# Order of weight and scratch loads, PSUM banks and semaphore waits in the MLP of a two-layer denoising backbone

## The diff under test

Four edits, all in the MLP. The prompt tiles R of the first quad write PSUM banks 4 to 7 instead of 0 to 3. For quads 1 to 7, SyncE issues the block loads BP, B11, B21 and T2 ahead of the two weight loads instead of behind them. In the first product P4 waits, as P3 does, for VectorE's C22 addition and no longer for the copy of P7's result. At the start of the second product TensorE waits for all stored results of the last pair at once, where before it waited for B22, and for the rest only ahead of P2.

```diff
     if g == QUADS - 1:
         return j % 6 if ph == 0 else 2 + j % 4
-    if ph == "R":
-        return j // 2 + (4 if g else 0)
-    return j if ph in ("P1", "P6", "P5", "P3") else 4 + j
+    return 4 + j // 2 if ph == "R" else j if ph in ("P1", "P6", "P5", "P3") else 4 + j
@@ block.sync
                 for g in range(1, QUADS):
                     last = g == QUADS - 1
-                    sp.wait_ge(da_sum.sem, da_sum.at(l, 4 * g))
-                    load_rows(g, 1)
-                    sp.wait_ge(da_op.sem, da_op.at(l, d_made_a(g - 1, "S1")))
-                    load_rows(g, 0)
                     if not last:
                         load_b(g, "BP")
                     load_b(g, "B11")
                     load_b(g, "B21")
                     if not last:
                         load_b(g, "T2")
+                    sp.wait_ge(da_sum.sem, da_sum.at(l, 4 * g))
+                    load_rows(g, 1)
+                    sp.wait_ge(da_op.sem, da_op.at(l, d_made_a(g - 1, "S1")))
+                    load_rows(g, 0)
                     for name in ("BP", "B12") if last else ("T3", "T1", "T4"):
                         load_b(g, name)
                     load_b(g, "B22")
@@ block.tensor, u_product
                         start = False
-                        if ph != "P3":
-                            pe.wait_ge(u_kept.sem, u_kept.at(l, 3 * p + {"P6": 1, "P5": 3, "P4": 2}[ph]))
+                        if ph in ("P6", "P5"):
+                            pe.wait_ge(u_kept.sem, u_kept.at(l, 3 * p + {"P6": 1, "P5": 3}[ph]))
                         else:
                             pe.wait_ge(u_read.sem, u_read.at(l, u_read_at(p, "C22")))
@@ block.tensor, second product
-                pe.wait_ge(h_made.sem, h_made.at(l, out_at(PAIRS - 1, "B22")))
+                pe.wait_ge(h_made.sem, h_made.at(l, len(OUTS)))
                 for g in range(QUADS - 1):
                     for ph, j in D_TILES:
                         pe.wait_ge(d_evac.sem, d_evac.at(l, d_bank_free(g, ph, j)))
-                        if (g, ph, j) == (0, "P2", 0):
-                            pe.wait_ge(h_made.sem, h_made.at(l, len(OUTS)))
```

## The program it belongs to

```python
def _layer(x, cond, pl, lambda_init, rope=None, ctx_kv=None):
    ...
    x = _layer_norm(DEEPNORM_ALPHA * x + g1 * y, pl['ln1_g'], pl['ln1_b'])
    h = x * (1 + sc2) + sh2
    m = jnp.square(jax.nn.relu(h @ pl['w_mlp1'])) @ pl['w_mlp2']   # 1024 -> 4096 -> 1024
    x = _layer_norm(DEEPNORM_ALPHA * x + g2 * m, pl['ln2_g'], pl['ln2_b'])
```

## The kernel as it stood

| | before |
|---|---|
| median of 3 runs | 3707.0 us (3703.26 to 3708.24) |
| profiled execution: time, span | 3707.0 us, 3705.0 us |
| granted TensorE clock, mean | 0.953 |
| TensorE busy | 3322.2 us (90% of the span) |
| GpSimd / VectorE / ScalarE busy | 1734.5 / 2034.1 / 1502.0 us |
| chain of waits, one steady quad: R, then the seven products | 11.51 us, 38.11 us |
| TensorE busy in the window 3367.88 to 3417.50 (one quad) | 49.62 of 49.62 us |
| chain of waits, period of a steady pair (3068.52 to 3094.16) | 25.64 us |
| median from issue to landing: 1024 KB of weights; the second 512 KB part of a block | 5.2 us; 5.0 us |
| data moved in the window 3318.26 to 3367.88 | 234 GB/s |

### Its profile

How to read it: one execution, slowest core, us unless ns; L and a number is a source line. 1 busy time by engine, 2 the same in 40 slices (tenths; PEclk the granted TensorE clock), 3 DMA queues, 4 the chain that set the end, 5 groups by cost and what they waited for, 6 DMA issues and landing times. The chain is left out here.

```text
span 3705.0 us, 47123 instructions
## 1 busy us (share of the span) xinstructions
PE 3322.2 (90%) x17666; PEld 2775.3 (75%) x17666; DVE 2034.1 (55%) x2855; ACT 1502.0 (41%) x2636; POOL 1734.5 (47%) x1170
## 2 busy tenths in 40 slices
PE   7898997898679998999988999788895999989997
PEld 4676875787568887888867677677774888878886
DVE  3147555875845543455552774487666545444456
ACT  3212154773555554211152113367525555531114
POOL 3336554201356564655464474530025565565542
PEclk8999999999889999999999999899997999999998
DMA  8577548513146567666317664664212565676651
GB/s 278 215 237 223 189 136 205 127 68 94 46 146 208 197 213 270 243 211 216 114 51 250 221 206 158 191 136 123 72 46 90 200 215 202 230 283 223 206 171 57
DMA packets 407016, 645.32 MB, mean 174 GB/s; under 512 B 23927, under 2 KB 237157, under 8 KB 405510
## 3 DMA queue, kind: packets, MB, share of 16 engines
q1 hardware_dynamic: 333314, 489.48, 40.8%
q10 hardware_dynamic: 73476, 152.83, 12.1%
HBM read 413.89 MB, written 219.94 MB: 171 GB/s over the span
## 5 line engine op out<-in xcount | busy, mean ns | idle before, releaser
L3271 DVE SCALAR_TENSOR_TENSOR XT<-PS,ADA,XT 128x512 f32<-128x512 f32 (+1 forms) x552 | 375.0, 688 | 386.5 <-PE PS L1915 237.3
L1116 POOL TENSOR_TENSOR RH<-RAW,ONE 128x512 fp32r<-128x512 f32 x144 | 154.6, 1094 | 448.5 <-PE PS L1385 233.0
L1385 PE MATMUL PS<-HH,RH 128*128 128x512 f32 (+1 forms) x1208 | 281.0, 377 | 22.2 <-issue 13.6
L1336 POOL TENSOR_TENSOR DAA<-DW,DAA 128x1024 fp32r<-128x1024 f32 x64 | 152.9, 2398 | 282.9 <-ACT DAA L2585 282.9
L1385 PEld LDWEIGHTS PS<-HH,RH 128*128 128x128 f32 x1208 | 210.2, 199 | 97.0 <-issue 64.6
L1270 POOL TENSOR_TENSOR UOA<-UW,UOA 128x512 fp32r<-128x512 f32 x128 | 164.7, 1307 | 202.5 <-ACT UOA L2567 198.8
L1385 PE MATMUL PS<-HL,RH 128*128 128x512 f32 (+1 forms) x1208 | 258.7, 357 | 0.0
L1385 PE MATMUL PS<-HH,RL 128*128 128x512 f32 (+1 forms) x1208 | 254.8, 353 | 0.0
L3081 DVE TENSOR_REDUCE STAT<-PS 128x1 f32<-128x1280 f32 (+1 forms) x160 | 203.6, 1276 | 79.9 <-PE PS L1729 76.9
L1270 POOL TENSOR_TENSOR UOS<-TSS,UOS 128x512 fp32r<-128x512 f32 x128 | 166.3, 1299 | 141.7 <-ACT UOS L2567 139.3
L1385 PEld LDWEIGHTS PS<-HL,RH 128*128 128x128 f32 x1208 | 206.9, 193 | 33.2
(11 more groups left out here) (338 smaller groups left out, 8239.7 us busy)
## 6 DMA issues: line engine op xcount, KB each, us to landing
hidden_scratch<-UNIT SPq DMA_DIRECT2D x136, 512.0 KB, 3.2
HH<-hidden_scratch SPq DMA_DIRECT2D x122, 512.0 KB, 4.1
HL<-hidden_scratch SPq DMA_DIRECT2D x122, 512.0 KB, 5.0
hidden_scratch<-XU SPq DMA_DIRECT2D x108, 512.0 KB, 3.4
ADW<-in_w_ada_dram ACTq DMA_DIRECT2D x80, 512.0 KB, 5.7
UW<-in_w_mlp_dram SPq DMA_DIRECT2D x32, 1024.0 KB, 6.8
DW<-in_w_mlp_dram SPq DMA_DIRECT2D x32, 1024.0 KB, 5.2
RAW<-const_dram SPq DMA_DIRECT2D x52, 512.0 KB, 4.1
```

The lines of the kernel that those rows point to most:

```text
L1116: nc.gpsimd.tensor_tensor(RH[:, s, part], RAW[:, p, part], ONE[:].broadcast_to([128, 512]), ALU.mult)\
L1336: P.tensor_tensor(d_a(name, 1), d_raw_a(name), d_a(name, 0).bitcast(F32), ALU.subtract)\
L1385: mm = pe.matmul(out, w[:, s, k * 128:(k + 1) * 128], m(k), start=(n == 0 and k == 0), stop=(n == 2 and k == KT - 1))
L3271: V.scalar_tensor_tensor(x, PS[:, d_bank(g, ph, j), half:half + tn], ADA[:, A_G2 + k, COND[q]:COND[q] + 1], x, ALU.mult, ALU.add).then_inc ...
```

## Forecast, written ahead of the run

The prediction took TensorE to bound the second product, with the weights little ahead of it. Stalls with slow restarts 90 us, the start 9 us and P4's wait 5 us sum to 104 us, giving 3811 us, between 3768 and 3862.

## Timing with the edit

Run time went up by 2.6%.

The changed kernel takes 3801.1 us (median, 3799.98 to 3802.83) against 3705.1 us: 1.0261 times as long, 95% interval 1.0243 to 1.0279, or some 96 us more. Its profiled span is 3797.7 us.

A forecast was written before the change was run, and what follows sets the result against it.

The forecast's parts named there:

- each quad's weights are asked for too late: Second product, quads 1 to 6 of two layers: weights queued behind T2 stall R's tile 4, 12 x 7.5 = 90 us.
- 11.5 us between the release and the weights' landing: Weight loads behind T2: T2's parts take about 5 us, the two weight halves some 3 us each.
- the stall of 5.8 us per quad: R's tile 4: A22 is ready 33.1 us after T2's release, but wanted 27.3 us after it.
- Slow restart: Rest of R after each stall: TensorE's matmuls run slowly after an idle stretch, some 1.7 us.
- Start of the second product: R's tiles 0 to 3 move behind the last output: about 4.5 us per layer, 9 us.
- the bank move gains nothing: First quad's R in PSUM banks 4 to 7: the bank change gains nothing that shows.
- P4's wait: First product, P4 waiting for the C22 addition: TensorE falls back once, then keeps step; 5 us in all.
- the plain product: First product: 2.1 us of P4 waiting charged to each pair, about 60 us; the prediction did not count it so.
- the case without stalls: Second product: weights land within about 5.7 us of T2's release, so only the start costs, about 3712 us.

## Afterwards

### Why the prediction was right, and which terms were off

**Main cause: each quad's weights are asked for too late.** The prediction said that weights queued behind the load of block T2 wait until product P6 of the quad before has freed T2's slot, and reach R's tile 4, the first prompt tile of its second half, some 6 us late, in six quads of each of two layers, for 90 us. In the profiles the stretch from the first quad's products to the last quad did take 87.3 us longer over both layers; with only the order of loads put back that loss was gone, and the kernel took 3714.1 us against 3701.6 us for the kernel before beside it.

**Step by step.** It put 11.5 us between the release and the weights' landing (its own parts, 5 us for T2 and twice 3 us for the weights, add up to 11), and 21.6 us from there to the low part that tile 4 needs; the trace of one quad shows 10.4 and 21.5 us. In nine of the twelve quads the weights landed 10.3 to 10.5 us after the release and TensorE waited 4.5 to 4.7 us; in three they landed after 11.5 to 11.9 us and it waited 5.7 to 6.1 us. So the step was right, and the stall of 5.8 us per quad, 70 us in all, was too large: the profile's 59.2 us of idle time over 12 waits is 4.9 us each.

**Release or bytes.** The prediction charged both the late release and T2's 1 MB ahead of the weights, rightly. With the same release but T2 behind the weights, the landing came after 7.6 us instead of 10.4 and the wait fell to 2.0 us. With the weights released one product earlier (5.4 us) and a block's 1 MB still ahead of them, next to no stall was left, with 0.9 us to spare in the quad that was read.

**Slow restart: right mechanism, term too small.** The prediction allowed 1.7 us per stall, 20 us in all, for TensorE's slow matmuls after a wait. The quads' 87.3 us less 59.2 us of waits leaves 28.1 us, 2.3 us for each of 12. Behind a 4.6 us stall the granted clock read 0.71 over R's second half, 0.50 at its start (1.2 of 2.4 GHz), and that half took 8.0 us. With 36 extra matmuls in each stall it read 1.00, the half took 6.0 us, and the quads got 23.4 us back. The Trainium skill's page "TensorE: Matmul & The Clock Gate", section "Part 1: The HAM clock gate", says that the default state is throttled and activity releases it; by that rule, too, a busy TensorE keeps its clock, and the trace agrees at 0.71 against 1.00.

**Start of the second product: 9 us predicted.** Moving the first half of R behind the last output was run alone, together with the bank move: in the profile the stretch from the first product to the first quad's P1 took 6.3 us longer over both layers, and the timed median rose by 5.8 us. The step was right, the term somewhat large; that the bank move gains nothing, as the prediction also said, was not shown by itself.

**P4's wait: 5 us predicted.** In the trace of the kernel before, the C22 addition that P4 now waits for ended 2.1 us after P4's start. The prediction did not multiply that by the pairs, as the period is also a loop through the other engines. P4's wait alone left a period of 25.70 us (25.64 before) and made the same stretch 7.9 us longer, the timed median 10.1 us. The term was too small, but far from the plain product, which the prediction put at about 60 us (2.1 us times 32 pairs is 67 us).

The predicted total, 3811 us, lies 10 us above the measured 3801.1 us. That the sum came so close (104 us predicted, 103 us in these two stretches, 96 us timed) is partly luck, as its errors cancel: the stalls were taken 10 us too long and the slow restarts 8 us too short, the start 3 us too dear and P4's wait 3 us too cheap. In the profiles the stages that no edit touches came out shorter in the changed kernel, so that the spans differ by 92.7 us. One sum was wrong: the case without stalls was put at 3712 us, while 3707 us with the prediction's own 9 and 5 us is 3721 us; with the order of loads put back the kernel took 12.5 us more than the kernel before.

### What to carry to other kernels

On a queue that issues in program order, a load inherits every wait of the loads ahead of it: ask what event releases it, how long its data then needs to be turned into operands, and when its consumer comes round. Here releasing the weights one product earlier, 5.4 us, decided between no stall and one in each quad. Multiply a new wait by its count only after checking whether the engine that waits sets the period.

### What the runs showed of the hardware

A stall costs more than its length once TensorE's clock falls. In the changed kernel TensorE waited 4.5 to 6.1 us in each of twelve quads, and behind every one of these waits R's second half ran at a mean granted clock of 0.64 to 0.78; in one of these quads it took 8.0 us, against 6.0 us at 1.00. With the weights still released late but T2 behind them, the waits were some 2 us, and the clock fell in five of the twelve quads (0.77) and stayed at 1.00 in seven; a wait of 1.92 us stands in both groups. So taking 2.9 us from the wait gave back about 4.4 us per quad: the quads fell from 378.0 and 380.9 us to 353.2 and 352.9 us, 52.8 us over 12. With matmuls put into the stalls the clock stayed at 1.00 in all twelve.
